# Layer A's memory attention and query/key norms placed between the tiles of its input projection

**Profiler page.** How to read it: one execution, slowest core, us unless ns; L and a number is a source line. 1 busy time by engine, 2 the same in 40 slices (tenths; PEclk the granted TensorE clock), 3 DMA queues, 4 the chain that set the end, 5 groups by cost and what they waited for, 6 DMA issues and landing times.

```text
span 1757.3 us, 25113 instructions
## 1 busy us (share of the span) xinstructions
PE 1659.9 (94%) x9891; PEld 1435.3 (82%) x9891; DVE 1287.9 (73%) x1144; ACT 1064.2 (61%) x1027; POOL 52.9 (3%) x80
## 2 busy tenths in 40 slices
PE   6999769998999899899999999999999999999993
PEld 6999658988999899778878788788788788887882
DVE  5587438655554565468888888888888888888886
ACT  5566213444443453467787777777777877777774
POOL 0000021000000000020000000000000000000001
PEclk9999869999999999789999999999999999999997
DMA  5545187153544664569999999999999999999993
GB/s 211 204 168 184 59 297 271 67 179 139 191 174 160 228 249 167 224 280 374 362 384 361 367 385 349 383 379 352 394 363 356 391 360 354 394 348 379 381 353 133
DMA packets 74675, 498.81 MB, mean 284 GB/s; under 512 B 8520, under 2 KB 8776, under 8 KB 20848
## 3 DMA queue, kind: packets, MB, share of 16 engines
q1 hardware_dynamic: 65680, 463.33, 69.5%
q0 software_dynamic: 8928, 34.54, 5.4%
HBM read 469.07 MB, written 28.77 MB: 283 GB/s over the span
## 4 chain that ended last, share of the span: by engine, by line
PE 88%; DVE 5%; ACT 4%; DMA 2%; issue 1%; ACTq 0%; POOL 0%; SPq 0%; POOLq 0%; DVEq 0%
PE PP L1508 75%; ACT whi L866 1%; PE PP L2007 1%; PE PP L1764 1%; PE PP L1502 1%; PE PP L1774 1%; DVE wlo L1369 1%; PE PP L1983 1%; DVE dlo L354 1%; ACT L866 1%; PE PP L1618 1%; PE PP L1752 0%; ACT dhi L348 0%; DMA ring<-in_kc 0%; PE PP L1626 0%
## 5 line engine op out<-in xcount | busy, mean ns | idle before, releaser
L1369 DVE TENSOR_TENSOR wlo<-raw,whi 128x2048 fp32r<-128x2048 f32 x339 | 775.1, 2291 | 138.7 <-ACT whi L866 138.4
L866 ACT ACTIVATE whi<-raw 128x2048 fp32r<-128x2048 f32 x339 | 649.3, 1919 | 229.2 <-PE PP L1508 229.1
L1508 PE MATMUL PP<-whi,xsh 128*128 128x512 f32 x896 | 358.7, 400 | 3.7 <-DVE xsl L1417 2.5
L1508 PE MATMUL PP<-whi,xsl 128*128 128x512 f32 x896 | 354.5, 396 | 0.0
L1508 PE MATMUL PP<-wlo,xsh 128*128 128x512 f32 x896 | 354.4, 395 | 0.0
L354 DVE TENSOR_TENSOR dlo<-ring,dhi 128x2048 fp32r<-128x2048 f32 (+2 forms) x86 | 177.9, 2069 | 137.0 <-ACT dhi L348 136.7
L1508 PE MATMUL PP<-uh,dhi 128*128 128x264 f32 x736 | 214.2, 291 | 8.7 <-DVE ul L941 8.4
L348 ACT ACTIVATE dhi<-ring 128x2048 fp32r<-128x2048 f32 (+2 forms) x86 | 149.1, 1734 | 113.6 <-PE PP L1508 105.8
L1508 PE MATMUL PP<-ul,dhi 128*128 128x264 f32 x736 | 211.9, 288 | 0.0
L1508 PE MATMUL PP<-uh,dlo 128*128 128x264 f32 x736 | 211.5, 287 | 0.0
L1508 PEld LDWEIGHTS PP<-whi,xsh 128*128 128x128 f32 x896 | 169.0, 189 | 46.5 <-DVE wlo L1369 5.4
(11 more groups left out here) (409 smaller groups left out, 1943.4 us busy)
## 6 DMA issues: line engine op xcount, KB each, us to landing
raw<-in_w_e SPq DMA_DIRECT2D x339, 1024.0 KB, 5.0
ring<-in_wi SPq DMA_DIRECT2D x22, 1024.0 KB, 4.8
ring<-in_a_in SPq DMA_DIRECT2D x18, 1024.0 KB, 4.8
slot_rows<-ring POOLq DMA_DIRECT2D x25, 512.0 KB, 16.0
ring<-in_wo SPq DMA_DIRECT2D x16, 704.0 KB, 4.0
ring<-in_mkv SPq DMA_DIRECT2D x8, 1024.0 KB, 4.9
ring<-in_a_out SPq DMA_DIRECT2D x8, 768.0 KB, 4.2
ring<-in_b_in SPq DMA_DIRECT2D x6, 1024.0 KB, 4.8
```

The lines of the kernel that those rows point to most:

```text
L866: a.activation(whi[c % XSET][:, :], raw_of(c), ACT.Copy).then_inc(s("w_hi"), 1)
L1369: v.tensor_tensor(wlo[c % XSET][:, :], raw_of(c), whi[c % XSET][:, :].bitcast(F32), ALU.subtract)\
L1508: mm = pe.matmul(out, lhs[l], rhs[r], start=first and i == 0, stop=last and i == 2)
```

**Old kernel.**

| | us |
|---|---|
| median of 3 runs | 1756.78 (1755.59 to 1757.13) |
| the profiled execution's own time | 1758.93 |
| its span | 1757.3 |
| PE (TensorE) busy | 1659.9 (94%) |
| DVE (VectorE) busy | 1287.9 (73%) |
| ACT (ScalarE) busy | 1064.2 (61%) |
| PE's share of the chain that ended last | 88% |

**Task.**

```python
# layer A (of two layers); 256 prompt rows (chunked delta rule) and 8 sample rows (recurrent), shared weights
u = rmsnorm(x, norm1)
qkv, z, b_logit, a_logit, cq = split(u @ w_in)          # 3072, 1024, 8, 8, 512 columns
act = silu(causal_short_conv(qkv, conv_buf, conv_w))     # 24 tiles of 128 channels
q, k, v = split(act); q = l2norm(q) * 128**-0.5; k = l2norm(k)
dn = gated_delta(q, k, v, g, beta, s0)                   # then normed and gated by silu(z)
xa = softmax(cq @ mk.T * 128**-0.5) @ mv                 # 4 heads, 256 memory tokens;
                                                         # sample rows use cached mk, mv (8 MB)
h = x + concat([dn, xa]) @ w_out
h = h + swiglu(rmsnorm(h, norm2), ffn_wi, ffn_wo)
# layer B: pooling mixer + the same kind of attention, then a top-2-of-8 expert SwiGLU
```

**Change tried.** The weight columns of the projection are put in the order cq (tiles 0 to 3), q, k, v (4 to 27), z (28 to 35). After the first four tiles, tiles alternate between banks 6 and 7; the others hold attention and norms. Attention and norms stand between the tiles in every engine's list. The cached chunks of layer A have three places of their own in SBUF and are loaded between the weight chunks. The sums of squares have eight places used twice. The history rows of the convolution are copied in two parts, since a place for chunks lies where the second part goes.

```diff
-B_BANK = [4, 5, 6, 7] + [6, 7] * 4
+A_BANK = [4, 5, 6, 7] + [6, 7] * 16
+B_BANK = A_BANK[:12]
+AQ, AZ = 4, 28
...
@@ DMA queue @@
+                if (kind, i) == ("a_in", 2):
+                    cached("kc0", 0, 0)
+                    cached("kc0", 1, 1)
+                if (kind, i) == ("a_in", 3):
+                    sp.wait_ge(s("mkv_mm"), 16)
+                    cached("kc0", 2, 2)
+                if (kind, i) == ("a_in", 6):
+                    sp.wait_ge(s("cache_mm"), 1)
+                    cached("kc0", 3, 0)
+                    sp.wait_ge(s("cache_mm"), 2)
+                    cached("vc0", 0, 1)
...
+                if (kind, i) == ("a_in", 9):
+                    sp.wait_ge(s("cache_mm"), 5)
+                    cached("vc0", 3, 1)
...
@@ ScalarE @@
+            for t in range(36):
+                a_evict(t)
+                if t % 2:
+                    next_high(AT["a_in", t // 2])
+                if t == 3:
...
+                    sample_query(0)
+                if t in (4, 5):
+                    prompt_exp(0, t - 4)
+                if t in (6, 7):
+                    prompt_turned(0, t - 6, PP[t - 6])
+                if t == 9:
...
+                    sample_exp(0, bank(4))
+                if t == 11:
...
+                    sample_weights(0, bank(5))
+                if t == 16:
+                    sample_out(0, bank(4))
...
+                if 8 <= t < 8 + CT:
+                    silu_of(t - 8)
...
+                if t == 26:
+                    a.wait_ge(s("l2_mm"), 4)
+                    a.activation(l2root, bank(3)[:, 0:ACTW], ACT.Sqrt, bias=epsc[:, 0:1]).then_inc(s("head_rt"), 1)
@@ VectorE @@
+            def l2_scale(x0, x1):
+                for x in range(x0, x1):
+                    v.wait_ge(s("l2_mm"), x + 5)
+                    v.scalar_tensor_tensor(out=act[:, x, :], in0=act[:, x, :], scalar=P ** -0.5 if x < H else 1.0,
+                                           in1=bank(x % 4)[:, 0:ACTW], op0=ALU.mult, op1=ALU.mult).then_inc(s("l2_done"), 1)
+
+            for c in range(16):
+                next_low(AT["a_in", c])
+                if c == 1:
+                    prompt_max(0, 0)
+                    prompt_share(0, 0)
+                    prompt_max(0, 1)
+                if c == 2:
+                    prompt_share(0, 1)
+                if c == 4:
+                    sample_max(0, bank(4))
+                    sample_share(0)
+                if c == 13:
+                    v.wait_ge(s("head_rt"), 1)
+                    v.reciprocal(l2inv, l2root).then_inc(s("head_inv"), 1)
+                if 2 <= c < 2 + CT // 2:
+                    convolved(c - 2)
+                if c == 14:
+                    l2_scale(0, H)
+                if c == 15:
+                    l2_scale(H, 2 * H)
@@ TensorE @@
+            def a_tile(t):
+                w = weights(AT["a_in", t // 2], KD)
+                if t >= 4:
+                    pe.wait_ge(s("ain_out"), t - 1)
+                tile(bank(A_BANK[t])[:, 0:T], w, (t % 2) * P, (uh[0], ul[0]), T, square).then_inc(s("ain_mm"), 1)
...
+            def l2_rows(r):
+                for x in range(4 * r, 4 * r + 4):
+                    if x >= 4:
+                        pe.wait_ge(s("l2_done"), x - 3)
+                    row_to_all(bank(x % 4)[:, 0:ACTW], l2inv, x).then_inc(s("l2_mm"), 1)
+
+            for t in range(5):
+                a_tile(t)
+            pe.wait_ge(s("ain_out"), AQ)
+            scores(0, 0)
+            a_tile(5)
+            scores(0, 1)
+            a_tile(6)
...
+            cached_scores(0, 0, from_idle(0, 1), bank(4))
+            cached_scores(0, 1, from_idle(1, 1), bank(4))
+            turn_shares(0, 0, PP[0])
+            a_tile(7)
+            cached_scores(0, 2, from_idle(2, 1), bank(4))
+            turn_shares(0, 1, PP[1])
+            a_tile(8)
+            cached_scores(0, 3, from_idle(0, 2), bank(4))
             attended(0)
...
+            a_tile(9)
+            a_tile(10)
+            turn_sample(0, bank(5))
+            a_tile(11)
+            a_tile(12)
             pe.wait_ge(s("sat_in"), 2)
+            cached_values(0, 0, from_idle(1, 2), bank(4))
+            a_tile(13)
...
+            a_tile(17)
+            l2_sums(1)
+            for t in range(18, 22):
+                a_tile(t)
+            l2_sums(2)
+            for t in range(22, 26):
+                a_tile(t)
+            l2_sums(3)
+            for t in range(26, 28):
+                a_tile(t)
...
+            pe.matmul(bank(5)[:, 32:160], ones[0:NS, :], gd[0:NS, :], start=True, stop=True).then_inc(s("coef_mm"), 1)
+            a_tile(28)
+            pe.wait_ge(s("head_inv"), 1)
+            for r in range(4):
+                l2_rows(r)
+                a_tile(29 + r)
+            for t in range(33, 36):
+                a_tile(t)
...
+            pe.wait_ge(s("l2_done"), 2 * H)
             grow(0, PP[0])
```

More of the change, by code:

```diff
@@ L68 @@
 NLVL = 7
-KINDS = [("mkv", 8, 2048, True), ("a_in", 18, 2048, True), ("kc0", 4, 2048, False), ("vc0", 4, 2048, False),
+KINDS = [("mkv", 8, 2048, True), ("a_in", 18, 2048, True),
          ("a_out", 8, 12 * P, True), ("wi", 22, 2048, True),
@@ L74 @@
 POOL_ORDER = [6, 7, 4, 5, 2, 3, 0, 1]
-B_BANK = [4, 5, 6, 7] + [6, 7] * 4
+A_BANK = [4, 5, 6, 7] + [6, 7] * 16
+B_BANK = A_BANK[:12]
+AQ, AZ = 4, 28
+EARLIER = [2, 2, 2, 2, 3, 3, 2]
 OUT_BANK = [2, 3, 0, 1, 4, 5, 6, 7]
@@ L211, in build @@
         assert 2640 + 4096 <= SCN
[L212 to L221, removed]
+        sqq = [cut(gen, SC + ACTW * i, ACTW) for i in range(8)]
+        l2root = cut(gen, SC + 6800, ACTW)
+        l2inv = cut(gen, SC + 6800 + ACTW, ACTW)
+        Pr = [cut(ubuf, 0, 2048), cut(gen, SC + 3192, 2048)]
+        PrT = [cut(gen, SC + 8 * ACTW, 2048), cut(ubuf, 0, 2048)]
+        assert 8 * ACTW + 2048 <= 4688
+        P32 = [cut(ubuf, 64, 256), cut(gen, SC + 7168, 256)]
+        O32 = [cut(ubuf, 320, P), cut(gen, SC + 7424, P)]
         DQ, DP = XH * NS * NS, MT * XH * NS * NS
-        q_diag = [cut(gen, SC + 6400, DQ), cut(gen, SC + 6400, DQ)]
+        q_diag = [cut(gen, SC + 6800 + 2 * ACTW, DQ), cut(gen, SC + 6400, DQ)]
         p_diag = [PrT[0][:, 0:DP], cut(gen, SC + 6400 + DQ, DP)]
@@ L287, in build @@
         place_i = at("place_i", tail + 720, 6, I32)
+        idle = [cut(ring, o, 2048) for o in (ARENA + CT * (PRE + ACTW), ARENA + CT * PRE + 2 * H * ACTW, ARENA + 2 * H * PRE)]
         zrow = cut(ring, ARENA + CT * (PRE + ACTW) + H * T, 256)
@@ L327, in read_by @@
             return {"mkv": ("mkv_mm", 2 * (i + 1)), "a_in": ("ain_mm", 2 * (i + 1)),
-                    "kc0": ("cache_mm", i + 1), "vc0": ("cache_mm", i + 5),
                     "a_out": ("aout_mm", i + 1), "wi": ("wi_mm", i + 1), "wo": ("wo_mm", i + 1),
@@ L390, in _, with cached @@
                     sp.dma_start(convio[:, 0:576], ins["convbuf"]).then_inc(s("convbuf_loaded"), 16)
+                def cached(kind_, x, home_):
+                    sp.dma_start(idle[home_], ins[kind_][x]).then_inc(raw_loaded[4 + home_], 16)
+                if (kind, i) == ("a_in", 2):
[9 more added lines that the diff above has]
+                    cached("vc0", 0, 1)
+                if (kind, i) == ("a_in", 7):
+                    sp.wait_ge(s("cache_mm"), 3)
+                    cached("vc0", 1, 2)
+                if (kind, i) == ("a_in", 8):
+                    sp.wait_ge(s("cache_mm"), 4)
+                    cached("vc0", 2, 0)
+                if (kind, i) == ("a_in", 9):
+                    sp.wait_ge(s("cache_mm"), 5)
+                    cached("vc0", 3, 1)
                 if (kind, i) == ("a_out", 0):
@@ L466, in _ @@
             pool.memset(zrow, 0.0).then_inc(s("ones_set"), 1)
+            pool.memset(q_diag[0], 0.0).then_inc(s("diag_zero"), 1)
             def store(dst, src):
@@ L474, in _ @@
                 pool.dma_start(outs["mv"][l], mv[l]).then_inc(s("kv_stored"), 16)
[L475 to L479, removed]
             pool.wait_ge(s("att_o"), 1)
@@ L483, in _ @@
             pool.memset(kq_diag, 0.0).then_inc(s("diag_zero"), 1)
+            pool.wait_ge(s("conv_state"), 2)
+            store(outs["conv"], convio)
             pool.wait_ge(s("ones_set"), 6)
@@ L612, in _, with history @@
             smp = pre[:, :, CW - 1 + SEQ:PRE].rearrange("p m (b j) -> p m b j", j=CW)
-            for b in range(NS):
+            def history(m0, m1):
                 cb = convio[:, 0:576].rearrange("p (m b j) -> p m b j", m=CT, b=NS)
-                a.activation(smp[:, :, b, 0:CW - 1], cb[:, :, b, :], ACT.Copy).then_inc(s("conv_rows"), 1)
+                for b in range(NS):
+                    a.activation(smp[:, m0:m1, b, 0:CW - 1], cb[:, m0:m1, b, :], ACT.Copy).then_inc(s("conv_rows"), 1)
+            history(0, 2 * H)
             def silu_of(m):
@@ L620, in silu_of @@
                 a.activation(act[:, m, :], act[:, m, :], ACT.Silu).then_inc(s("conv_silu"), 1)
[L622 to L647, removed]
             def sample_query(l):
```

(178 more changed lines are left out.)

**Estimate beforehand.** The 58.0 us gap between layer A's projection and the delta rule was to shrink: 185.75 + 25 moved work + 13 norm waits + 2 evictions = 226, not 243.8; 1756.8 - 18 = 1739 us, 8 in 10 between 1729 and 1748.

**Outcome.** About level: a run takes 0.24% less time than it did.

The changed kernel takes 1751.85 us (1749.86 to 1753.03, ten runs) against 1755.51 us for the kernel before on the same chip: ratio 0.9976, interval 0.9966 to 0.9986. That is 3.7 us less, where 18 were forecast, and the time lies above the stated range of 1729 to 1748 us.

What follows compares the result with a forecast made beforehand.

Steps and rivals of the forecast that it cites:

- the work that was moved: Attention and norms between layer A's projection tiles: the work stays on TensorE's path, about 25 us, with no waiting for chunks.
- 2 for evictions: Projection tiles of layer A: a further 2 us go to evictions, since only two banks alternate now.
- the waits at the norms: Key norms at the projection's end: VectorE's in-order low halves delay the reciprocal 3 us and each scaling half about 5: 13 us.
- the step that took everything around these waits at full clock: Gap before the delta rule: 36.7 us of TensorE work, scaled by granted clocks, is 26.6 us at full clock.
- the waiting for softmax disappears: Attention put between projection tiles, where TensorE runs at full clock: waiting for softmax disappears, with no us charged.
- strongest other way: Last ten tile pairs: two alternating banks and in-order queues stall TensorE some 3 us each, 30 us, 1769 us; slower 0.04.

**Why the prediction was wrong.**

**What happened.** The change takes attention and key norms off a stretch of their own and puts them between projection tiles; it was to start the delta rule 18 us earlier, and it starts it 4.6 us earlier (239.2 instead of 243.8 us). The main cause is the order of VectorE's list at the key norms. The reciprocal of the norms and each half of the scaling stand behind the making of a later weight chunk's low half, which itself waits for a tile's eviction and its high half, and TensorE waits 2.6 us once and 9.9 us in two further waits for them. With VectorE's list reordered there and nothing else, the kernel took 1733.9 us, ratio 0.9867 (0.983 to 0.9904) to the kernel before, instead of 0.9976 (0.9966 to 0.9986), and the last tile ended at 218.8 us instead of 239.2. These are 20.4 of the 25.9 us that the stage lost to VectorE's late work; the rest is the sample's softmax, below. So the large gain that the change makes possible was spent inside the stage itself.

**Right: the work that was moved.** About 25 us of attention and norms were put down as staying on the path, with the waits for the cached chunks gone. The trace of the changed kernel has no wait for a chunk. With both late places mended, the stage ended at 213.3 us; the sum without those waits had been 213: the old end of the projection, 185.75, plus 25 of moved work and 2 for evictions. That the two agree so closely is in part luck. In that kernel's chain of waits the moved matmuls take 23.4 us and no wait for an eviction shows, but the 36 tiles take 109.1 us instead of 107.0 and start 1.3 us later, and one wait of 0.7 us is left.

**Right: the waits at the norms.** They were forecast, from VectorE working its list in order, as 3 + 5 + 5 = 13 us, and the trace shows 12.5 us at those places. The Trainium skill says the same of the queue: "Perfetto Trace Analysis", section "Tensor Engine Instruction (MATMUL, LD_WEIGHTS)", has ScalarE and VectorE as strict FIFO. The trace agrees: VectorE stood idle for 10.8 us ahead of a low half, and for the last 5.3 of them the scaling behind it in the list was ready.

**Wrong: the step that took everything around these waits at full clock.** The prediction scaled the old stretch's 36.7 us of TensorE work to 26.6 at full clock and charged only the waits in addition. But each wait of TensorE for 5 us was followed by matmuls at a granted clock of 0.53 (206.0 to 213.7 us) and 0.50 (222.5 to 230 us), which is the lower level of 1.2 GHz for nearly all of them: one tile took 5.27 us instead of 3.1, and the last four took 14.33 instead of 11.9. With the same waits filled by unused matmuls, this came back (3.10 and 11.87 us): 5.7 us in the stage, and ratio 0.9948 (0.9932 to 0.9964) to the kernel before instead of 0.9976. The prediction had the falling clock in its own rows, 0.65 and 0.60 where the kernel before waited, and used it only for what was there before. The Trainium skill describes this kind of loss in "TensorE: Matmul & The Clock Gate", section "HAM oscillation — how this bites in real kernels", with waits for DMA. The trace agrees, for waits on VectorE, with the numbers above.

**Wrong: a wait that was not in the sum.** The prediction said that between the tiles the waiting for softmax disappears, and put it at nothing. The sample's softmax has the same shape as the norms: its maximum stands behind the low half of weight chunk 6, and its exponential behind tile 9's eviction and high half. TensorE waited 3.5 us, with two tiles at 7.37 instead of 5.84 us behind it. With that softmax one step earlier in both lists, tile 26 began 5.4 us sooner and the kernel took 1747.5 us, ratio 0.9957 (0.9941 to 0.9972) to the kernel before. The prediction had looked for this shape only at the end.

**Wrong: the rows between the waits.** Four spread norms take 0.70 us when the scaling keeps up. Behind each of the two long waits they took 2.42 us, since each row needs the place of one that is being scaled at that moment; with the waits filled and the clock up it was still 1.84 us. The difference to 0.70, twice 1.14, is 2.3 us that belong to the late scaling and not to the clock.

**The balance.** For the end of the stage 185.75 + 25 + 13 + 2 = 225.75 us was forecast, 239.2 measured: 13.4 us more. The softmax's 5.4, the clock's 5.7 and the rows' 2.3 make 13.4; smaller errors cancel. On one side stand 2 us for evictions, which no run shows as a wait on a tile's bank, 1.6 us too much for the moved work and 0.5 for the waits at the norms; on the other, in the kernel with both places mended, 2.1 us for longer tiles, the wait of 0.7 and the start 1.3 us later.

**Ruled out.** The forecast's strongest other way was that two alternating banks would hold TensorE up on each pair of tiles. No such wait is in the trace; with the list mended, tiles followed each other at 3.1 us with the same two banks.

**What to carry to other kernels.**

When work is put into the gaps of a pipeline, look, for each engine, at what stands directly ahead of the inserted work in that engine's list, and at what that waits for; an idle engine does not help where the item in front of it is not ready. A wait of TensorE is to be priced with the clock behind it: here 16.0 us of waits taken away gave 25.9 us; of the other 9.9, 2.3 were rows that waited for their places and about 7.5 matmuls at the low clock. Where such a wait is found at one place of the change, the same pattern is to be sought at every other place where a chain of three engines was cut into one list.

**What was not expected of the hardware.**

Unused matmuls in the waits, 94 of 264 columns, made the stage from its tile 26 on 5.7 us shorter with the reasons for the waits left as they were, since the granted clock from 186 to 240 us was then 1.00 instead of 0.81.

The same wait of 2.6 us for the reciprocal was followed by a tile of 3.13 us in the changed kernel and of 4.31 us where the sample's softmax had been moved: the granted clock there was 1.00 in one and 0.70 in the other, while behind the 5 us waits it fell in both.

Taking the waits out shortened the stage by more than the time: with VectorE's order alone, the stage was 20.4 us shorter, but layer A's output projection began 16.2 us sooner in the profiled runs (345.2 and 361.4 us). Between them the matmuls on the state's columns took 5.37 us at a clock of 0.68 instead of 3.70 at 1.00, and the delta rule's matmuls ahead of them (L1767) 3.75 us at 0.50 instead of 2.04 at 1.00. The waits ahead of the two groups were nearly the same in both kernels (2.5 and 2.3 us, 3.1 and 3.1), so their length does not tell why the clock differed; it was not tried.
